# The ungated half of an up-projection with activation rows stationary and split weights moving, issued four blocks ahead

## The diff under test

The `b` products swap operands. The rows, times the norm's gain, are split into f32r parts HX (a high part by ScalarE, the rest by VectorE, one more instruction on each for every tile of X1) and stand still; the `b` weights are split like the `down` weights and move. Blocks are taken in groups of four (the last has two): a `b` slot now holds 2 of the 8 row-tiles of the contraction for 4 x 128 = 512 channels, so a slot is 6 matmuls of 512 columns in place of 8 float32 products of 128 columns (in the last group 12 of 256 columns). The result has rows on the partitions; ScalarE scales it by the row norm (b_rows, once a group), TensorE transposes it back into PSUM in 128x128 tiles (b_turn, 22 tiles in all), and VectorE multiplies it with the GELU from there, so read_b goes. The first four `b` slots come ahead of norm2 and of a(0), and in step f TensorE then does a(f), b(f+4), down(f-2), up to f = 17; steps 18 to 21 have no `b`. There are 22 more slots to split, through 5 pairs of buffers in the MLP (3 and the 2 of WL). The first five of these splits stand beside out(3) to out(7); from then on a step splits one `b` and one `down` slot for the next step. The split of the last `down` slot stands behind the GELU and the product of the last block. The transposes of X1 (`rows`) move from behind block 2 to behind a(0), into banks 4 and 5.

```diff
...
 HELD = 5
+
+
+B_GROUP = 4
+B_GROUPS = [(g, min(B_GROUP, NF - g)) for g in range(0, NF, B_GROUP)]
+B_LATE = 2
 def weight_slots():
...
     s.extend([("sb_out", b) for b in range(KT // 2)])
     s.extend([("out", b) for b in range(KT)])
     for f in range(NF):
-        s.extend([("a", f), ("b", f)])
+        if f == 0:
+            s.extend([("b", x) for x in range(B_GROUP)])
+        one("a", f)
+        if f + B_GROUP < NF:
+            one("b", f + B_GROUP)
         if f >= 2:
             one("down", f - 2)
     s.extend([("down", f) for f in range(NF - 2, NF)])
...
 WARM_UP = 18
 EARLY = 4
-SPLIT = [n for n, s in enumerate(SLOTS) if s[0] in ("K", "V", "down")]
+SPLIT = [n for n, s in enumerate(SLOTS) if s[0] in ("K", "V", "b", "down")]
+FFN_SPLIT = SPLIT.index(LAST_VALUE) + 1
+
+
+def pair_places():
+
+    at, before, last = [], [], {}
+    for i in range(len(SPLIT)):
+        at.append(i % PAIRS if i < FFN_SPLIT else (i - FFN_SPLIT) % (PAIRS + B_LATE))
+        before.append(last.get(at[i]))
+        last[at[i]] = i
+    return at, before
+
+
+PAIR_AT, PAIR_BEFORE = pair_places()
 def raw_places():
...
         GF = sbuf(two, "GF", [P, D])
         FA = sbuf(two, "FA", [P, 2, Q])
         FC = sbuf(two, "FC", [P, 2, OWN])
-        FB = sbuf(two, "FB", [P, 2, OWN])
+        BR = sbuf(two, "BR", [P, 2, B_GROUP * P])
+        HX = sbuf(two, "HX", [P, 2, KT, OWN], f32r)
+        rst = sbuf(two, "rst", [P, 1])
+        WL = sbuf(two, "WL", [P, B_LATE, 2, 1024], f32r)
         FP = sbuf(two, "FP", [P, 2, OWN])
         GH = sbuf(two, "GH", [P, 4, 2, OWN], f32r)
         two.close()
...
             return RA[:, b, :] if b < RAW_A else RBW[:, b - RAW_A, :]
         def pair(n):
-            return WA[:, SPLIT.index(n) % PAIRS]
+            b = PAIR_AT[SPLIT.index(n)]
+            return WA[:, b] if b < PAIRS else WL[:, b - PAIRS]
         def w_loaded(n):
             return raw_ld[RAW_AT[n][0]], 16 * (RAW_AT[n][1] + 1)
...
         assert n == FIRST_OUT
         stream_halves([], [], [], add_steps(0)[:0], add_steps(0), add_steps(1))
         for b in range(3, KT):
-            stream(*add_steps(b - 1))
+            his, los = split_to(FFN_SPLIT + b - 2)
+            stream(*add_steps(b - 1), *his, *los)
         steps += add_steps(KT - 1) + add_steps(KT)
+        for _ in range(B_GROUP):
+            stream()
+        steps.append(("norm2",))
         for f in range(NF):
-            his, los = split_to(SPLIT.index(LAST_VALUE) + 1 + min(f + 1, NF))
-            steps += his
+            ahead = ("down", f - 1) if f else ("b", B_GROUP + 1)
+            his, los = split_to(SPLIT.index(SLOTS.index(ahead)) + 1)
+            steps += his[:1]
+            stream(*([("gelu", f - 1), ("product", f - 1)] if f else []), ("read_a", f))
+            steps += los[:1] + his[1:]
             if f == 0:
-                stream_halves([], [("norm2",)], [("read_a", 0)], [("conv", 0), ("read_b", 0)])
-            else:
-                stream(("gelu", f - 1), ("read_a", f))
-                stream(("conv", f), ("read_b", f), *([("rows",)] if f == 2 else []))
-            steps += los
+                steps += [("rows",), ("b_rows", 0)]
+            if f + B_GROUP < NF:
+                stream()
+                if f % B_GROUP == B_GROUP - 1 or f + B_GROUP == NF - 1:
+                    steps.append(("b_rows", (f + B_GROUP) // B_GROUP))
+            if f % B_GROUP == 0:
+                steps.append(("b_turn", f // B_GROUP))
+            steps.append(("conv", f))
+            steps += los[1:]
             if f >= 2:
                 stream()
-        steps.append(("gelu", NF - 1))
+        his, los = split_to(len(SPLIT))
+        steps += [("gelu", NF - 1), ("product", NF - 1)] + his + los
         for f in range(NF - 2, NF):
             stream()
         assert n == NS
...
                 def hi(n):
                     i = SPLIT.index(n)
                     act.wait_ge(*w_loaded(n))
-                    if i >= PAIRS:
-                        act.wait_ge(*multiplied(SPLIT[i - PAIRS]))
+                    if PAIR_BEFORE[i] is not None:
+                        act.wait_ge(*multiplied(SPLIT[PAIR_BEFORE[i]]))
                     act.activation(pair(n)[:, 0, :], raw(n), ACT.Copy).then_inc(w_hi, 1)
                 act.wait_ge(g_ld, 16)
...
                     act.wait_ge(o_x, b + 1)
                     act.activation(H2[:, b, :], X1[:, b, :], ACT.Copy, scale=g_ffn[:, b:b + 1]).then_inc(r_h, 1)
                     act.activation(X1S[:, b, :], X1[:, b, :], ACT.Square).then_inc(r_sq, 1)
+                    act.activation(HX[:, 0, b, :], X1[:, b, HALO:Q], ACT.Copy,
+                                   scale=g_ffn[:, b:b + 1]).then_inc(r_xh, 1)
                 def norm2():
                     act.preload_act_table_set("natural_log_exp_and_others")
...
                                    scale=conv_w[:, 2, f:f + 1], bias=conv_b[:, f:f + 1]).then_inc(f_c0, 1)
                 def gelu(f):
+                    c = FC[:, f % 2, :]
                     act.wait_ge(f_c2, f + 1)
-                    act.activation(FC[:, f % 2, :], FC[:, f % 2, :], ACT.Gelu).then_inc(f_g, 1)
+                    act.activation(c, c, ACT.Gelu).then_inc(f_g, 1)
+
+                def b_rows(g):
+                    act.wait_ge(f_b, sum(B_GROUPS[g]))
+                    act.wait_ge(r_rw, 1)
+                    if g >= 2:
+                        act.wait_ge(f_bt, g - 1)
+                    w = B_GROUPS[g][1] * P
+                    act.activation(BR[:, g % 2, 0:w], bank(2 * (g % 2) + 1, w), ACT.Copy,
+                                   scale=rst[:, 0:1]).then_inc(f_bs, 1)
+
+                def product(f):
                     act.wait_ge(f_p, f + 1)
                     if f >= 4:
                         act.wait_ge(f_dn, f - 3)
...
                     dve.wait_ge(xo_ld, 16)
                     dve.tensor_tensor(X1[:, b, :], bank(OUT_BANK[b], Q), XO[:, b, :], ALU.add).then_inc(o_x, 1)
+                def norm_x(b):
+                    dve.wait_ge(r_xh, b + 1)
+                    dve.scalar_tensor_tensor(HX[:, 1, b, :], X1[:, b, HALO:Q], g_ffn[:, b:b + 1],
+                                             HX[:, 0, b, :].bitcast(f32), ALU.mult, ALU.subtract).then_inc(r_xl, 1)
+
                 def norm2():
                     dve.wait_ge(r_rc, 1)
                     dve.tensor_scalar(RS[:, 1, 0:HALO], RS[:, 1, 0:HALO], keep[:, 0:1], None,
                                       ALU.mult).then_inc(r_kp, 1)
+                    dve.tensor_tensor(junk[:, 0:P], RS[:, 1, HALO:Q], ident[:, :], ALU.mult).then_inc(r_dg, 1)
+                    dve.wait_ge(r_dg, 1)
+                    dve.tensor_reduce(rst[:, :], junk[:, 0:P], AX.X, ALU.add).then_inc(r_rw, 1)
                 def read_a(f):
                     dve.wait_ge(f_a, f + 1)
...
                     dve.scalar_tensor_tensor(c, a[:, 0:OWN], conv_w[:, 0, f:f + 1], c,
                                              ALU.mult, ALU.add).then_inc(f_c2, 1)
-                def read_b(f):
-                    dve.wait_ge(f_b, f + 1)
-                    if f >= 2:
-                        dve.wait_ge(f_p, f - 1)
-                    dve.tensor_tensor(FB[:, f % 2, :], bank(2 * (f % 2) + 1, OWN), RS[:, 1, HALO:Q],
-                                      ALU.mult).then_inc(f_bs, 1)
-
-                def gelu(f):
+                def product(f):
+                    g, i = divmod(f, B_GROUP)
                     dve.wait_ge(f_g, f + 1)
-                    dve.wait_ge(f_bs, f + 1)
+                    dve.wait_ge(f_bt, g + 1)
                     if f >= 2:
                         dve.wait_ge(f_l, f - 1)
                         dve.wait_ge(f_h, f - 1)
-                    dve.tensor_tensor(FP[:, f % 2, :], FC[:, f % 2, :], FB[:, f % 2, :], ALU.mult).then_inc(f_p, 1)
+                    dve.tensor_tensor(FP[:, f % 2, :], FC[:, f % 2, :],
+                                      PS[:, 6 + g % 2, i * P:(i + 1) * P], ALU.mult).then_inc(f_p, 1)
                     dve.wait_ge(f_h, f + 1)
                     dve.tensor_tensor(GH[:, f % 4, 1, :], FP[:, f % 2, :], GH[:, f % 4, 0, :].bitcast(f32),
                                       ALU.subtract).then_inc(f_l, 1)
                 def rows():
                     dve.wait_ge(x_tr, 2)
-                    dve.tensor_copy(XR[:, :], two_banks(6)).then_inc(x_rd, 1)
+                    dve.tensor_copy(XR[:, :], two_banks(4)).then_inc(x_rd, 1)
                 def final():
                     dve.wait_ge(gf_ld, 16)
...
                     if half != 0:
                         last.then_inc(f_a, 1)
-                def up_b(n, f, half=None):
-                    w = w_view(n, KT)
+                def up_b(n, f):
+                    g, i = divmod(f, B_GROUP)
+                    each = KT // B_GROUPS[g][1]
+                    width = 1024 // each
+                    w = pair(n).rearrange("p h (k c) -> p h k c", k=each)
                     wait_weights(pe, n)
```

(54 more changed lines are left out.)

## What the kernel has to compute

```python
h = rms_norm(x, norm_ffn_g[layer])
up = h @ w_ffn_up[layer]                       # (1024, 1024) @ (1024, 2 * 2816)
a = causal_depthwise_conv(up[..., :D_FF], ffn_conv_w[layer], ffn_conv_b[layer])   # width 3
b = up[..., D_FF:]
x = x + (jax.nn.gelu(a, approximate=False) * b) @ w_ffn_down[layer]
...
return rms_norm(x, norm_final_g)
```

## Baseline

| What | Before |
|---|---|
| time, median of 3 runs (lowest to highest) | 451.34 us (451.25 to 451.69) |
| time of the profiled execution | 450.89 us |
| its span on the slowest core (all cores) | 449.2 us (445.9 to 449.2) |
| PE busy | 438.9 us, 98% |
| PEld / DVE / ACT busy | 404.7 (90%) / 235.0 (52%) / 183.8 us (41%) |
| HBM read | 70.31 MB |
| chain that ended last, by engine | PE 95%, DMA 2%, ACT 1%, DVE 1% |
| from 360 to 420 us: DMA share, GB/s | 0.96 to 0.98, 314 to 320 |
| granted PE clock, core 5 (the slowest) | 0.997 |

### Profiler output for the unedited kernel

One profiled execution on the slowest core, in us unless ns is written; L12 is line 12 of the kernel. 1 busy time (PEld: TensorE's weight loads), 2 busy tenths in 40 slices (PEclk: granted clock), 3 DMA queues, 4 the chain that ended last, 5 costly groups with the idle time before them and its releaser, 6 DMA issues.

```text
span 449.2 us, 7998 instructions; the slowest of 8 cores (445.9 to 449.2 us)
## 1 busy us (share of the span) xinstructions
PE 438.9 (98%) x3160; PEld 404.7 (90%) x3160; DVE 235.0 (52%) x558; ACT 183.8 (41%) x377; POOL 13.5 (3%) x26
## 2 busy tenths in 40 slices
PE   6999999999999999999999999999999999999994
PEld 6789997799977999888999999999999999999993
DVE  1794715754134440266855767633217565556554
ACT  3973423323324223346445634413255434443444
POOL 1014000100000010000000000000000000000001
PEclk9999999999999999999999999999999999999998
DMA  7982040240101100220400199978999999999401
GB/s 192 352 274 77 1 142 0 95 165 24 48 0 48 47 2 1 95 93 1 154 37 1 31 314 316 359 251 254 263 331 300 287 306 316 314 317 329 170 1 47
DMA packets 21476, 71.34 MB, mean 159 GB/s; under 512 B 2424, under 2 KB 3868, under 8 KB 21440
## 3 DMA queue, kind: packets, MB, share of 16 engines
q1 hardware_dynamic: 21152, 70.32, 47.8%
q10 hardware_dynamic: 288, 0.52, 0.5%
HBM read 70.31 MB, written 0.52 MB: 158 GB/s over the span
## 4 chain that ended last, share of the span: by engine, by line
PE 95%; DMA 2%; ACT 1%; DVE 1%; SPq 0%; issue 0%; DVEq 0%
PE PS L1291 20%; PE PS L1272 15%; PE PS L1316 10%; PE PS L1494 9%; PE PS L1507 9%; PE PS L1531 7%; PE PS L1245 4%; PE PS L1473 3%; PE PS L1443 3%; PE PS L1358 3%; PE PS L1431 3%; DMA XT<-in_xt 2%; PE PS L1414 2%; PE PS L1458 2%; PE PS L1389 2%; PE PS L1306 2%
## 5 line engine op out<-in xcount | busy, mean ns | idle before, releaser
L1291 PE MATMUL PS<-WA,HT 128*128 128x256 f32 x768 | 96.8, 284 | 0.0
L1291 PEld LDWEIGHTS PS<-WA,HT 128*128 128x128 f32 x768 | 93.0, 188 | 1.9 <-issue 1.2
L1272 PE MATMUL PS<-HT,WA 128*128 128x512 f32 x288 | 70.9, 398 | 0.0
L1272 PEld LDWEIGHTS PS<-HT,WA 128*128 128x128 f32 x288 | 53.1, 188 | 12.8 <-issue 0.7
L1531 PE MATMUL PS<-WA,GH 128*128 128x512 f32 x132 | 35.5, 407 | 0.0
L649 ACT ACTIVATE WA<-RA 128x1024 fp32r<-128x1024 f32 x20 | 21.1, 1057 | 32.2 <-DMA RA<-in_weights 11.8
L1494 PEld LDWEIGHTS PS<-H,RBW 128*128 128x128 f32 x256 | 31.1, 190 | 1.3
L1494 PE MATMUL PS<-H,RBW 128*128 128x130 f32 x256 | 31.3, 275 | 0.0
L1507 PE MATMUL PS<-H,RBW 128*128 128x128 f32 x256 | 31.2, 275 | 0.0
L1316 PEld LDWEIGHTS PS<-HQ,RA 128*128 128x128 f32 x256 | 30.2, 190 | 0.5
L1316 PE MATMUL PS<-HQ,RA 128*128 128x130 f32 x256 | 30.6, 274 | 0.0
(11 more groups left out here) (157 smaller groups left out, 650.2 us busy)
## 6 DMA issues: line engine op xcount, KB each, us to landing
RBW<-in_weights SPq DMA_DIRECT2D x72, 512.0 KB, 6.6
RA<-in_weights SPq DMA_DIRECT2D x48, 512.0 KB, 5.3
XT<-in_xt SPq DMA_DIRECT2D x7, 512.0 KB, 11.3
RA<-in_weights SPq DMA_DIRECT2D x4, 256.0 KB, 9.2
XO<-in_xt SPq DMA_DIRECT2D x1, 520.0 KB, 12.1
BT<-in_rel_win SPq DMA_DIRECT2D x1, 512.0 KB
GF<-in_norm_final_g SPq DMA_DIRECT2D x1, 512.0 KB, 8.0
XT<-in_xt ACTq DMA_DIRECT2D x1, 256.0 KB, 6.2
```

Of the source, the lines that this page charges most:

```text
L1272: last = pe.matmul(bank(groups[g][4]), w[:, i, k, :], HT[:, j, k, c * 512:(c + 1) * 512], start=k == 0 and i == j, stop=k == KT - 1 and i ...
L1291: last = pe.matmul(PS[:, groups[g][4], x * 256:(x + 1) * 256], HT[:, j, 4 * kh + k, kt * P:(kt + 1) * P], w[:, i, k, :], start=kh == 0 and ...
```

## On the chip

Run time stayed within half a per cent, down by 0.46%.

| What | Before | After |
|---|---|---|
| median of 14 runs, taken in turn | 451.64 us | 449.87 us |
| time of the profiled execution | 450.89 us | 448.61 us |
| spans of the cores in it | 445.9 to 449.2 us | 444.8 to 446.5 us |
| MLP, start of its first product to end of its last (from the timelines) | 112.16 to 112.17 us on every core | 109.12 to 110.42 us by core |
| granted PE clock, mean over the span | 0.996 to 0.998 | 0.991 to 0.998 |

The ratio is 0.9954, 95% interval 0.994 to 0.9968: faster by about 2.1 us (0.0046 x 451; 1.4 to 2.7 by the interval), where 4 us had been forecast. (Single executions that were disturbed, with one die at a lower clock, are left out of the ratio.)

What follows compares the result with a forecast made beforehand. TensorE was taken to set the pace in the MLP: 10.6 us saved on slots, less 2.4 and 0.7 us, gives about 7.5; minus about 3.5 of waiting, 4 us saved. Expected 447.3 us, within 445.0 to 451.0.

Steps and rivals of the forecast that it cites:

- 7.5 us less work on TensorE: In the MLP: 10.6 us saved by 22 new `b` slots, less 2.4 us for transposes and 0.7 us for returning to float32.
- 3.5 us of waiting: In the MLP: about 3.5 us of TensorE's gain lost to waiting, mostly in its last steps and at its end.
- the saving of a slot: MLP `b` slots: 1.78 us falls to the `down` form's 1.28 us, about 0.50 us saved in each of 22.
- the 22 transposes: Added on TensorE in the MLP: at about 0.11 us each they cost 2.4 us.
- The narrow last group: Last group of `b` blocks in the MLP: some 0.4 us of the slots' saving lost.
- the 0.7 us for going back to float32: TensorE in the MLP: an estimated 0.7 us added for returning to float32 six times.
- 1 us in steps 18 to 21: MLP steps without `b`: TensorE's step falls to 3.2 us, VectorE's chain of about 3.5 us ends last, about 1 us lost.
- 2.5 us at the end: MLP end: last split waits for last GELU and product; 8.15 us becomes about 10, waiting costs some 2.5 us.
- A stall at the start of the MLP: Start of the MLP: it may stall by a few tenths of a us.
- The strongest way to the other side: MLP: ScalarE and VectorE need 5 us or more per two-split step; old pace, tail lost, about 453 us; slower given 0.15.

## Afterwards

### Why the prediction was wrong: the direction held, but a slot saves less than was read, and the wait at the end costs clock as well

The change makes the kernel about 2.1 us faster (ratio 0.9954); 4 us were forecast, as 7.5 us less work on TensorE minus 3.5 us of waiting. The runs show about 6.1 us less work, minus about 3.0 us of waiting, minus about 0.95 us for a clock that falls in that wait. So two steps failed: the saving of a slot, put at 0.50 us where it is 0.39, and the clock, which the forecast put at nothing. The main cause of the measured outcome is the end of the MLP: TensorE waits there, 2.2 us at a stretch for the split of the last `down` slot, and the waiting and the clock take back some 4 of the 6.1 us. Against the forecast, which had the waiting in it, the 1.9 us that are missing are 1.4 us of work and 0.95 us of clock, less 0.5 us of waiting that did not come.

1. **TensorE's saving was over-rated by about 1.4 us: one price was read from the wrong view.** The forecast priced the new `b` slot, six f32r matmuls of 512 columns (f32r is the form in which high and low parts of float32 values are multiplied in three passes), like the old `down` slot. That was right, but it read 1.28 us for it from the starts of two groups of weight loads. The chain of waits gives 1.39 for that slot before the change and 1.40 for the new one after, and with every `b` product done twice the MLP grew by 1.40 us a slot (30.78 / 22). The old `b` slot cost 1.78, so a slot saves 0.38 to 0.39 and not 0.50; a step shows the same as a whole, 4.98 to 4.58 us. The starts misled because the loads of an f32r slot behind float32 products start 0.03 us ahead of its products and those of the float32 slot behind it 0.23 us ahead, so the f32r slot looks short and the float32 slot long. The smaller terms: the 22 transposes cost 2.4 us as forecast (0.44 for four), though the forecast's own row, eight in 1.0 us, gives 0.125 each and not its 0.11. The narrow last group lost nearly nothing (1.42 us a slot), where 0.4 us was forecast. No run shows the 0.7 us for going back to float32: a step with four transposes is 0.44 us longer than one without, which is the transposes alone. In all 22 x 0.385 - 2.4 = 6.1 us less work.

2. **The waiting was foreseen in sum, but not where it falls.** After the start of the last `a` product, a(21), the MLP took 7.92 us before; without its `b` product (1.78) 6.14 us of work are left there. With the wait filled by products of constants it took 9.14 to 9.16 us on every core, so 3.0 us is waiting; 3.5 had been forecast. But the forecast was 1 us in steps 18 to 21, where there is no `b`, and 2.5 us at the end. In steps 18 to 20 TensorE lost nothing (3.19 us a step, 3.42 with two transposes, where its work is 1.79 + 1.39 and 0.22 for the transposes), although VectorE needed 3.31: VectorE's lag is paid only in step 21, with 0.26 us ahead of the last but one `down` product and 2.2 us ahead of the last, whose split stands behind the last block's product. That the two terms add up to nearly the right sum is in part luck. A stall at the start of the MLP, forecast as a few tenths, isn't in the trace.

3. **What the forecast did not have: TensorE's clock falls because of that wait, and the slowest of eight cores sets the time.** Around the wait the granted clock fell from 1.00 to 0.50 on six of eight cores, and the last product took up to 2.93 us in place of 1.65: up to 1.28 us more, by core. Before, with no gap ahead of it, the end of the MLP took 7.92 us on all eight cores. The Trainium skill ("TensorE: Matmul & The Clock Gate", Part 1) says that the array's clock is gated between 2.4 and 1.2 GHz by how busy TensorE has been; the trace agrees in the two levels, and the filled wait, with 1.65 to 1.67 us on every core and a ratio of 0.9933, shows that idle time is the cause. With the wait filled the whole kernel gains 3.0 us (0.0067 x 451), as much as its MLP; without, 2.1. So the clock costs about 0.95 us, a rough size, since the intervals of the two ratios overlap.

4. **One line at the end shows what the wait costs.** The steps up to the last `a` product save 4.25 us on every core, and the last stretch gives 1.2 to 2.5 us back, most on the cores whose clock fell. Putting the last split ahead of the last block's product makes the wait 0.75 us, keeps the clock whole on all cores and gives 446.27 us against 451.08 (ratio 0.9897): about 4.6 us, more than twice the gain. The MLP then takes 107.63 to 107.66 us, 4.5 less than before; some 1.5 us of the 6.1 still goes into waiting.

5. **The strongest way to the other side did not happen.** ScalarE and VectorE were feared to need 5 us a step; the step took 4.58 us and is TensorE's: 1.79 + 1.40 + 1.39. In that stretch VectorE waited for TensorE: this timeline line of the kernel after, core 5, shows its read of the `a` product held up for 0.50 us.

```profile
390.26 0.29 DVE L1171 TENSOR_TENSOR FA<-PS,RS 128x130 f32<-128x130 f32 x1 [0.50 <-PE PS L1552]
```

The slot's price fell to 1.40 / 1.78 = 0.79 of what it was, a little above three quarters. The Trainium skill ("FP8 and Floating Point Precision", TensorE Precision Notes) gives true float32 four passes through the array. Three passes in place of four are in line with the measured price.

### What to carry to other kernels

Price a slot from the chain of waits or from the length of a whole step, not from the distance between two groups of weight loads, which shifts cost from one group to another; doing the group twice settles it. When TensorE gets a wait in a stretch where it had none, look at its clock there on every core: the time is that of the slowest one. And when work is moved onto helper engines, look where the list of steps ends: work that stands ahead of its use everywhere else can land behind the last dependency there. A chain that leaves an engine does not say that the engine waits at that point: here TensorE's wait came three steps later.

### What the runs showed of the hardware

A wait of 2.2 us at the end of a long busy stretch was enough for the granted clock to fall to half on six of eight cores, at different moments (on core 1 before the last product began, on core 5 near its end), while with 0.75 us the last product ran at 1.60 to 1.62 us on all eight. With every `b` product done twice, the same wait of 2.2 us made the last product slower on six of eight cores again (2.02 to 2.89 us, 1.65 and 1.66 on the other two). Six f32r matmuls of 512 columns cost 1.39 to 1.40 us, behind float32 products or behind their own kind; twelve of 256 columns cost 1.42, and four float32 transposes of 128x128 0.44.
